# Squares of x turned and added by VectorE, fewer warm-ups, another order of splits and loads in a hybrid attention layer

### What is the reference?

```python
def rms_norm(x, gain):
    return x * rsqrt(mean(x * x, axis=-1) + EPS) * gain

h = rms_norm(x, norm_gain)                      # x: 1024 tokens x 1024
qa, ka, va, ga, qb, kb, vb, gb, fb = split(h @ w_in)
# A: 8 heads of 64, 2 key heads, window of 128 (2 chunks of 64), sinks, relative bias, normed q and k
ya = window_attention(rms_norm(qa), rms_norm(ka), va, sinks, rel_bias_table)
# B: 8 heads of 64, causal softmax(q.k / 8 + c_t - c_s), c = cumsum(log_sigmoid(fb + b_forget)), normed q and k
yb = forgetting_attention(rms_norm(qb), rms_norm(kb), vb, log_f)
y = concat(ya * silu(ga), yb * silu(gb))
out = x + y @ w_out
```

### What was edited?

The squares of x are no longer added by matmuls with a column of ones before key tile 7; after the last key tile 8 tiles of squares are turned by TensorE and VectorE adds each along its columns. The means are split into a rounded part and the rest, and the own rows are picked by one rounded matmul for each of the three row sets. There are 12 warm-ups in place of 18. Slices 0 and 1 of the keys are taken term by term. The load of c for pair 0 stands between the two halves of gate A's weights, ahead of the bias windows. The order of splits, key stores, turns and bias steps on VectorE and ScalarE is changed; VectorE stores the turned own keys. Output pieces 1 and 2 take slices 0 to 5 in turn. "..." marks what is left out.

```diff
 HOLD = 5
-WARM_UPS = 18
+WARM_UPS = 12
...
 
-TURNS = [(n, "dve" if n in ("K1", "K3", "K5", "K7") else "act") for n in TURNED_FIRST] + [
+TURNS = [(n, "dve" if n in ("K1", "K3", "KA", "K5", "K7") else "act") for n in TURNED_FIRST] + [
...
         small = place("small", [P, 512], F32)
+        own_hot = place("own_hot", [P, 3, P], F32R, o_q + 5120)
...
         def v_bank(t):
-            return V_BANKS[1] if t == 1 else V_BANKS[0]
+            return V_BANKS[1] if t == 0 else V_BANKS[0]
...
 
-        x_sums = ps[:, 0, HALF - NT:HALF]
-        picked = ps[:, 1, 0:3 * NT]
+        x_turned = ps[:, 0:2, :].rearrange("p b (j c) -> p (b j) c", c=P)
+        picked = ps[:, 1, 0:6 * NT].rearrange("p (j n t) -> p j n t", j=3, n=2)
         toep_made = ps[0:NH, LOW_BANK, 0:TOEP]
...
             sp.dma_start(c_dram, c_rows[:, :]).then_inc(s_cw, 16)
+            load_w("GA", [0])
+            sp.wait_ge(s_cw, 16)
+            load_c(0)
+            load_w("GA", [1])
             sp.wait_ge(s_toepw, 16)
             sp.wait_ge(s_proj, proj_no("SM"))
             for r in range(2):
                 for u in range(2):
                     window = bass.AP(tensor=toep_dram.tensor, offset=r * TOEP, ap=[[1, CHUNK], [2 * TOEP, NP], [1, P]])
                     sp.dma_start(prob_a[seat(r, u), :, u, :], window).then_inc(s_spread, 16)
-            sp.wait_ge(s_cw, 16)
-            load_c(0)
-            load_w("GA")
             load_c(1)
...
             gain_own(HIGH)
+            pool.wait_ge(s_rows, 16)
+            nc.gpsimd.tensor_copy(own_hot[:, :, :], own_row[:, :, :]).then_inc(s_hot, 1)
             gain_own(REV)
             for t in range(NT):
                 norm_keys(t)
 
-            pool.wait_ge(s_spread, 64)
-            first = prob_a[:, :, 0, 0:CHUNK]
-            nc.gpsimd.tensor_scalar(first, first, given[:, C_FIRST:C_FIRST + 1], None, ALU.add).then_inc(s_bm, 1)
+            def rule_out_first():
+                pool.wait_ge(s_spread, 64)
+                first = prob_a[:, :, 0, 0:CHUNK]
+                nc.gpsimd.tensor_scalar(first, first, given[:, C_FIRST:C_FIRST + 1], None, ALU.add).then_inc(s_bm, 1)
 
             pool.wait_ge(s_mask, 2)
             for p in range(NP):
+                if p == 1:
+                    rule_out_first()
...
                     square_x(NK - 1, 0)
+                if k == 5:
+                    store_k(0)
             for t in range(4):
-                store_k(t)
+                if t > 0:
...
                 square_x(2 * t, 1)
                 square_x(2 * t + 1, 1)
             store_k(4)
...
             store_k(6)
+            split_own_hi(REV)
+            split_hi("SM", range(2))
+            store_k(7)
+            split_hi("SM", range(2, 4))
             x_rstd(0, slice(0, NT))
-            split_own_hi(REV)
-            split_hi("SM", [0])
             square("K0")
             square("K1")
-            store_k(7)
-            split_hi("SM", range(1, 4))
             square("K2")
             act.wait_ge(s_f, 3)
             nc.scalar.activation(fneg[:, :], fneg[:, :], ACT.Exp).then_inc(s_fa, 1)
             act.wait_ge(s_fa, 1)
             nc.scalar.activation(fneg[:, :], fneg[:, :], ACT.Ln, bias=1.0).then_inc(s_fa, 1)
             square("K3")
...
             rstd("KA")
-            split_hi("QA", range(3))
+            split_hi("QA", range(2))
+            square("QB")
+            split_hi("QA", [2])
             store_turned("K2")
-            square("QB")
+            rstd("QB")
             split_hi("QA", [3])
-            rstd("QB")
...
             exp_scores(0, 0)
-            split_hi("GA", [3])
             exp_scores(0, 1)
             store_turned("QA")
             store_low(0)
...
                     dve.wait_ge(s_xsum, 1)
-                    nc.vector.tensor_scalar(x_ms[:, tiles], x_sums, 1.0 / DM, EPS,
+                    nc.vector.tensor_reduce(x_ms[:, tiles], x_turned, AX.X, ALU.add).then_inc(s_xred, 1)
+                    dve.wait_ge(s_xred, 1)
+                    nc.vector.tensor_scalar(x_ms[:, tiles], x_ms[:, tiles], 1.0 / DM, EPS,
                                             ALU.mult, ALU.add).then_inc(s_xms, 1)
                 else:
 
                     dve.wait_ge(s_pick, 1)
-                    nc.vector.tensor_tensor(own_ms, picked, given[:, C_TILE:C_TILE + 3 * NT], ALU.mult).then_inc(s_own, 1)
+                    of_tile = given[:, C_TILE:C_TILE + 3 * NT].rearrange("p (j t) -> p j t", t=NT)
+                    nc.vector.tensor_tensor(own_ms.rearrange("p (j n t) -> p j n t", j=3, n=2), picked,
+                                            of_tile.unsqueeze(2).to_broadcast([P, 3, 2, NT]), ALU.mult).then_inc(s_own, 1)
                     dve.wait_ge(s_own, 1)
-                    nc.vector.tensor_reduce(x_ms[:, tiles], own_ms.rearrange("p (j t) -> p j t", t=NT),
+                    nc.vector.tensor_reduce(x_ms[:, tiles], own_ms.rearrange("p (j m) -> p j m", j=3),
                                             AX.X, ALU.add).then_inc(s_xms, 1)
                 dve.wait_ge(s_xms, 2 * group + 1)
                 nc.vector.tensor_scalar(x_eps[:, tiles], x_ms[:, tiles], EPS, None, ALU.mult).then_inc(s_xms, 1)
+                if group == 0:
+                    nc.vector.tensor_copy(x_parts[:, 0, :], x_ms[:, tiles]).then_inc(s_part, 1)
+                    dve.wait_ge(s_part, 1)
+                    nc.vector.tensor_tensor(x_parts[:, 1, :], x_ms[:, tiles], f32(x_parts[:, 0, :]),
+                                            ALU.subtract).then_inc(s_part, 1)
 
...
 
-            def bias_a():
-
+            def bias_a(units):
                 dve.wait_ge(s_bm, 1)
                 dve.wait_ge(s_gain, 3)
-                for n in range(NH):
+                for n in units:
                     p, u = n % 4, n // 4
                     dve.wait_ge(s_Sa, 1)
                     nc.vector.tensor_tensor_reduce(
-                        prob_a[:, p, u, :], ps[:, HIGH_BANK + u, p * P:(p + 1) * P], prob_a[:, p, u, :], 1.0,
+                        prob_a[:, p, u, :], ps[:, HIGH_BANK + 1 - u, p * P:(p + 1) * P], prob_a[:, p, u, :], 1.0,
                         no_sink[:, NP * u + p:NP * u + p + 1], ALU.add, ALU.min, mx_a[:, n:n + 1]).then_inc(s_La, 1)
...
                 split_x_lo(k, 1)
-            for t in range(4):
+                if k == 5:
+                    store_k(0)
+            for t in range(1, 4):
...
             store_k(6)
-            mean_squares(0, slice(0, NT))
             split_own_lo(HIGH)
             split_own_lo(REV)
             split_lo("SM", [0])
+            store_k(7)
+            mean_squares(0, slice(0, NT))
+            split_lo("SM", [1])
             sum_squares("K0")
+            forget_logs()
+            split_lo("SM", [2, 3])
             sum_squares("K1")
-            store_k(7)
-            forget_logs()
-            split_lo("SM", range(1, 4))
             sum_squares("K2")
...
             split_lo("QA", range(2))
+            sum_squares("QB")
             store_turned("K3")
             split_lo("QA", [2])
-            sum_squares("QB")
-            split_lo("QA", [3])
+            store_turned("KA")
             norm_own("QB")
             store_turned("K5")
+            split_lo("QA", [3])
             store_turned("K7")
             split_lo("GA", range(2))
             sum_squares("QA")
             norm_own("QA")
             bias_scores(0, 0)
             bias_scores(0, 1)
-            split_lo("GA", [2, 3])
+            split_lo("GA", [2])
+            bias_a(range(0, 4))
+            split_lo("GA", [3])
+            bias_a(range(4, NH))
+            sink_args()
             dens_b(0)
             store_middle(0)
-            bias_a()
             dens_a()
             bias_scores(1, 0)
             bias_scores(1, 1)
             set_gate(0, gate_a, rd_a, (s_ard, 2))
-            split_lo("GB", range(2))
+            split_lo("GB", [0])
             dve.wait_ge(s_T, turned_no("A1"))
             nc.vector.tensor_copy(pT_a[:, :, 1, :], turned("A1")).then_inc(s_Td, 1)
...
                 if t == 0:
-                    pe.wait_ge(s_ka, 5)
-                    pe.wait_ge(s_xms, 1)
+                    pe.wait_ge(s_kd, 7)
                 elif t == 1:
-                    pe.wait_ge(s_kd, 7)
+                    pe.wait_ge(s_xred, 1)
...
 
-            def sum_squares_of_x():
+            def turn_squares_of_x():
                 pe.wait_ge(s_acc, 6)
-                pe.wait_ge(s_ka, 5)
+                pe.wait_ge(s_cst, 1)
+                pe.wait_ge(s_ka, 6)
                 for i in range(NT):
-                    mm = nc.tensor.matmul(x_sums[:, i:i + 1], x_sq[:, i // 4, i % 4 * P:(i % 4 + 1) * P], ones[:, 0:1],
-                                          start=True, stop=True)
-                mm.then_inc(s_xsum, 1)
+                    last = turn(x_turned[:, i, :], x_sq[:, i // 4, i % 4 * P:(i % 4 + 1) * P])
...
 
-            for term, ready in enumerate(((s_whi, s_xhi), (s_wlo,), (s_xlo,))):
```

(119 more changed lines are left out.)

### What did one profiled run look like?

How to read it: one execution, slowest core, us unless ns; L and a number is a source line. 1 busy time by engine, 2 the same in 40 slices (tenths; PEclk the granted TensorE clock), 3 DMA queues, 4 the chain that set the end, 5 groups by cost and what they waited for, 6 DMA issues and landing times.

```text
span 171.1 us, 3173 instructions; the slowest of 8 cores (169.5 to 171.1 us)
## 1 busy us (share of the span) xinstructions
PE 166.0 (97%) x1242; PEld 144.5 (84%) x1242; DVE 113.0 (66%) x201; ACT 98.2 (57%) x177; POOL 37.9 (22%) x32
## 2 busy tenths in 40 slices
PE   7999999999999999999999997999999999999993
PEld 7999999999999898878888585868587888898893
DVE  0477668979799985998870489567643920796520
ACT  2589769700495928745770568957294521974300
POOL 2950000069300007419052050222400000000000
PEclk9999999999999999999999999999999999999999
DMA  4999999960018079199799933997630089940011
GB/s 108 258 305 299 222 312 321 332 246 4 2 15 232 5 230 243 34 257 245 142 173 260 296 95 50 238 385 163 145 135 0 0 203 165 329 165 4 4 63 62
DMA packets 11791, 28.84 MB, mean 169 GB/s; under 512 B 1176, under 2 KB 3712, under 8 KB 10496
## 3 DMA queue, kind: packets, MB, share of 16 engines
q1 hardware_dynamic: 11776, 28.64, 60.8%
HBM read 28.07 MB, written 0.56 MB: 167 GB/s over the span
## 4 chain that ended last, share of the span: by engine, by line
PE 76%; DMA 10%; DVE 6%; issue 3%; SPq 2%; ACT 1%; POOL 0%; DVEq 0%; POOLq 0%
PE ps L1123 27%; PE ps L1061 11%; PE ps L1063 11%; PE ps L1062 11%; DMA w_raw<-w_main_in 6%; PE ps L1057 4%; DMA c_rows_dram<-c_rows 4%; DVE w_lo L797 4%; PE ps L1141 4%; PE ps L1262 3%; PE ps L1190 2%; SPq L378 2%; DVE small L804 1%; PE ps L1135 1%; ACT w_hi L517 1%
## 5 line engine op out<-in xcount | busy, mean ns | idle before, releaser
L797 DVE TENSOR_TENSOR w_lo<-w_raw,w_hi 128x1024 fp32r<-128x1024 f32 (+1 forms) x28 | 33.7, 1240 | 19.6 <-ACT w_hi L517 19.5
L517 ACT CAST w_hi<-w_raw 128x1024 fp32r<-128x1024 f32 (+1 forms) x28 | 26.4, 984 | 18.5 <-DMA w_raw<-w_main_in 9.6
L1123 PE MATMUL ps<-kf_hi,hT_hi 128*128 128x256 f32 (+1 forms) x128 | 35.1, 283 | 0.0
L1123 PE MATMUL ps<-kf_hi,hT_lo 128*128 128x256 f32 (+1 forms) x128 | 35.1, 283 | 0.0
L1123 PE MATMUL ps<-kf_lo,hT_hi 128*128 128x256 f32 (+1 forms) x128 | 35.0, 282 | 0.0
L1061 PE MATMUL ps<-w_hi,hT_hi 128*128 128x512 f32 x64 | 25.8, 403 | 0.0
L1063 PE MATMUL ps<-w_hi,hT_lo 128*128 128x512 f32 x64 | 25.0, 391 | 0.0
L1062 PE MATMUL ps<-w_lo,hT_hi 128*128 128x512 f32 x64 | 25.0, 390 | 0.0
L1123 PEld LDWEIGHTS ps<-kf_hi,hT_hi 128*128 128x128 f32 x128 | 23.7, 189 | 0.0
L1123 PEld LDWEIGHTS ps<-kf_hi,hT_lo 128*128 128x128 f32 x128 | 23.6, 188 | 0.0
L1123 PEld LDWEIGHTS ps<-kf_lo,hT_hi 128*128 128x128 f32 x128 | 23.6, 188 | 0.0
(11 more groups left out here) (163 smaller groups left out, 311.0 us busy)
## 6 DMA issues: line engine op xcount, KB each, us to landing
w_raw<-w_main_in SPq DMA_DIRECT2D x10, 1024.0 KB, 9.7
xs<-xT_in SPq DMA_DIRECT2D x15, 256.0 KB, 7.3
kf_raw<-w_kf_in SPq DMA_DIRECT2D x8, 260.0 KB, 7.9
spare_lo<-c_rows_dram SPq DMA_DIRECT2D x8, 256.0 KB, 6.1
w_raw<-w_out_in SPq DMA_DIRECT2D x2, 1024.0 KB, 7.7
last_raw<-w_out_in SPq DMA_DIRECT2D x2, 1024.0 KB, 13.9
kv_raw<-xqT_in SPq DMA_DIRECT2D x2, 512.0 KB, 14.3
w_raw<-w_sm_in SPq DMA_DIRECT2D x2, 512.0 KB, 5.4
```

The lines of the kernel that those rows point to most:

```text
L517: nc.scalar.copy(w_hi[SLOT[chunk]][:, ks, 0:c], raw_of(chunk)[:, ks, 0:c]).then_inc(s_whi, 1)
L797: nc.vector.tensor_tensor(w_lo[s][:, ks, 0:c], raw_of(chunk)[:, ks, 0:c], f32(w_hi[s][:, ks, 0:c]), ALU.subtract).then_inc(s_wlo, 1)
L1123: mm = nc.tensor.matmul(dst, (hT_hi, hT_hi, hT_lo)[term][:, t, k, :], (kf_hi, kf_lo, kf_hi)[term][:, k, cols_k], start=(k == 0 and term == ...
```

### What were the times without the change?

| | before |
|---|---|
| single times, us | 172.08, 188.59, 188.88 |
| median, us | 188.59 |
| the profiled execution's own time, us | 172.82 |
| its span on the slowest core, us | 171.1 |
| spans of the 8 cores, us | 169.5 to 171.1 |
| granted TensorE clock, mean of each core | 0.998 to 1.0 |
| TensorE busy in the span | 166.0 us (97%) |
| VectorE busy | 113.0 us (66%) |
| ScalarE busy | 98.2 us (57%) |
| GpSimd busy | 37.9 us (22%) |
| mean DMA rate | 169 GB/s |

### What was predicted before the run?

TensorE was taken to bound the kernel. Terms 1.1 + 0.8 + 0.3 + 1.2 = 3.4 us, less 0.3 us for VectorE, made 3.1 us (1.8%): from 172.1 to 169.0 us, range 167.3 to 171.8.

### Did it help?

Run time went down by 1.5%.

| | before | after |
|---|---|---|
| single times with every core at full clock, us | 172.08, 173.31 | 169.99, 170.09, 170.95, 171.03 |
| median of all times, us | 188.74 | 170.99 |
| the profiled execution's own time, us | 172.82 | 169.99 |
| its span on the slowest core, us | 171.1 | 168.2 |
| mean span of its 8 cores, us | 170.24 | 167.68 |

The ratio is 0.9853, 95% interval 0.9813 to 0.9893: 1.5% faster. Four of the six times before and two of the six after are 188 us and more; there, some cores had a granted clock near 0.84, and they are left out of the ratio. The ratio leans on few times of the kernel before. The gain is thus 1.0 to 1.5%.

What follows compares the result with a forecast made beforehand.

Steps and rivals of the forecast that it cites:

- That TensorE bounds the kernel: Whole kernel: TensorE is busy 166.0 of 171.1 us, so time comes only from taking work or its 1.25 us wait off it.
- Squares of x: Sums of squares on TensorE: 16 records taking 1.68 us become 8 turns taking 0.87 us, saving 0.8 us.
- Earlier start of the keys: Kernel start: twelve warm-up records fewer would be 1.3 us, but first rounded key weights come at 5.77 us, so 1.1 us.
- taking the first two slices term by term keeps the lead: Key slices 0 and 1: TensorE works while the rests are still being made, keeping the start's 1.1 us lead.
- Picking own rows: Picking own rows on TensorE: 6 records taking 0.57 us become 3 short ones, saving 0.3 us.
- The wait at the turn of the pair-0 probabilities: TensorE's 1.25 us wait, hanging on gate A's late weights, goes with earlier loads and later splits, saving 1.2 us.
- the new load order is needed for the rest to get through: Loads of c and gate A's first half issued earlier: wait expected gone though TensorE arrives 2.2 us sooner.
- The 0.3 us taken back for VectorE: VectorE, nearly full around 47 to 61 us, adds 1024 columns and must split small weights 2 us sooner: 0.3 us lost.
- The way to the other side: TensorE overtakes VectorE's weights, waits of 0.5 to 1 us, first keys at half rate: about 172.5 us, not faster.

Runs made afterwards that it cites:

- the new start: Kernel before with only 12 warm-ups and slices 0 and 1 of the keys taken term by term; mean span 169.28 us, 0.7 us less than before.

### Why was the prediction right in direction and too large?

The main cause of the measured 1.0 to 1.5%: TensorE is busy nearly without a break from the first key matmul to the last output piece, so work taken off it, and an earlier first key, arrive at the end of every core. In the two profiled executions, in the mean of the eight cores, the keys start 1.22 us sooner, the squares cost 0.81 us less of TensorE (1.68 us for 16 narrow float32 records against 0.87 us for 8 turns), picking about 0.25 us less, and a wait of 0.23 us in the mean is gone: 2.5 us, and the last output add came 2.55 us sooner. This pair flatters the change. Over all executions the cores at full clock took 167.89 us in the mean against 170.0 us, 2.1 us less, and the single parts taken back one at a time cost 0.75 us (18 warm-ups), 0.73 us (squares by a column of ones) and 0.51 us (old order of loads), 2.0 us in all. The prediction gave 3.1 us (1.8%) and 169.0 us; the changed kernel took 169.99 to 171.03 us.

- That TensorE bounds the kernel, and that only its work and its one wait count, was right. The chain of waits after the change is 98% TensorE. VectorE was busy 4 us longer, and the end did not feel it.
- Squares of x, priced at 0.8 us: right. With the squares added by a column of ones again, the cores at full clock took 168.62 us in the mean against 167.89 us, 0.73 us more.
- Earlier start of the keys, priced at 1.1 us: the first key matmul did come 1.22 us sooner, but less of that reaches the end. With 18 warm-ups again in the changed kernel the mean span was 0.75 us longer; with only the new start put into the kernel before it was 0.7 to 0.9 us shorter. So this term was too large by some 0.2 to 0.4 us. Its reason was wrong on some cores too. I had removed 12 warm-up records at 0.109 us each and taken the arrival of the first key weights as the bound. On three of the eight cores after the change all 24 records ran at the slow rate, 5.49 us, and the keys started at 6.18 us though the weights were there at 5.23 to 5.69 us. The first key matmuls then ran at the slow rate as well (8 in 1.38 to 1.62 us, against 1.20 us in the kernel before).
- That taking the first two slices term by term keeps the lead was right: with slice 1 waiting for all its splits again, seven of eight cores waited 0.4 to 1.3 us for them, and the mean span was 0.5 us longer.
- Picking own rows, priced at 0.3 us: about 0.25 us in the traces, not tried apart.
- The wait at the turn of the pair-0 probabilities, priced at 1.2 us: this is the step that failed. It was read from the profile of the slowest core, where it lasted 1.25 us, and added in full. Only one other core had it, for 0.57 us; and the slowest core ended only 0.6 us after one that had no such wait (171.1 against 170.5 us). With only the order of loads changed in the kernel before, the wait was gone on all eight cores, and the ratio was 0.9992 (0.9978 to 1.0005). The term is worth 0.1 to 0.2 us by itself.
- That the new load order is needed for the rest to get through: partly right. With the old order put back the changed kernel's cores took 0.5 us more in the mean, and one of two profiled cores waited 0.92 us at that turn. Without the other changes the order is worth 0.1 us, with them 0.5 us, still under half of the 1.2 us.
- The 0.3 us taken back for VectorE: not needed. No wait of TensorE for a split shows between 53 and 101 us after the change, on any core. VectorE adds the 1024 columns in 1.22 us, once in the kernel.
- The way to the other side, a time of 172.5 us by waits for the small, query and value weights: it did not come. The part of it about the start did in part: the first 8 key matmuls took 0.2 to 0.4 us longer on three cores.

The terms left without the wait are 1.1 + 0.8 + 0.3 = 2.2 us, near the 2.1 us of the mean spans. Part of that is luck: the start was priced too high by about as much as the order of loads gave once the rest was in place. Not tried apart: the rounded picking, the order of the last output pieces, and the order of splits on VectorE and ScalarE. Of the output pieces the trace shows no gain: from the scores of attention A to the last add the lead went from 2.58 to 2.55 us.

### What carries over to other kernels?

A profile of the slowest core shows the waits of that core. Before a wait is added to a sum, look at the same instruction on the other cores: its worth is at most the gap to the next core that does not have it, here 0.6 us of 1.25 us, and less once other causes change which core is slowest. One pair of profiled executions also misleads on sizes: here it showed 2.56 us where the cores of all executions show 2.1 us. Where one engine is 97% busy, price a change by that engine's records and by the start; then ask of every order that feeds it whether it has the slack for the lead.

### What was not expected of the hardware?

The same warm-ups take different times on different cores of one execution. In the kernel before, 36 records took 6.01 to 7.08 us. In another execution with the same warm-ups, that of the kernel with only the load order changed, they took 5.66 to 7.23 us, and core 0, the slowest of the eight at it before, was the quickest. TensorE's records in stretches of the start (us, busy, count, granted clock, DMA share, GB/s), core 0 and then core 7 of the kernel before, and core 2 of the changed kernel:

```profile
5.04:6.04 1.00, 1.00 (x7) 1.00 0.55 155
6.04:7.04 1.00, 1.00 (x7) 1.00 0.89 252
7.04:8.04 1.00, 1.00 (x11) 1.00 1.05 279
```

```profile
1.04:5.04 4.00, 4.00 (x20) 1.00 0.79 174
5.04:6.04 1.00, 1.00 (x12) 1.00 0.92 190
```

```profile
5.04:6.04 1.00, 1.00 (x6) 1.00 0.61 156
6.04:7.04 1.00, 1.00 (x7) 1.00 0.95 249
7.04:8.04 1.00, 1.00 (x10) 1.00 0.95 266
```

Core 7 goes over to the faster rate at about 5 us, core 0 only at about 7 us, both busy with warm-ups since 1.04 us; core 2 of the changed kernel also at about 7 us, although its warm-ups had ended by then and it was at the keys. A record that runs over the edge of a stretch is counted in both. The 24 warm-ups that ran wholly at the slow rate took 5.49 us, 0.229 us each, and 8 turns of the same shape later in the kernel 0.109 us each. The two rates stand nearly as 1 to 2, like the two levels of the clock, 1.2 and 2.4 GHz, yet the column of the granted clock reads 1.00 in all of these stretches. So the moment differs between cores by 2 us, and this spread set most of the order of the cores that had no wait: the cores with long warm-ups (0, 5 and 6, 7.0 to 7.1 us) ended at 170.3 to 170.5 us, those with short ones and no wait (3 and 7, 6.0 to 6.2 us) at 169.5 to 169.6 us. The Trainium skill, "TensorE: Matmul & The Clock Gate", section "What's actually happening", says that the slow start is a span of time and not a number of matmuls, and that it varies from run to run. These rows agree: core 0 of the kernel before and core 2 of the changed one issued different matmuls at the start and both went over at about 7 us, and the moment varied by 2 us between the cores of one execution.
